# GLA level sums as full-tile matmuls, and the query scaling of the delta rule on VectorE

## The diff under test

For GLA, the four 64-row matmuls per head pair and half tile, of 7 x 64 columns each, become 128-row matmuls over all 128 columns of four levels at a time; the eighth "level", the plain cumulative sum, comes with them, so that the separate matmuls for it and its own exponential fall away. Each of the five units of a pair has its own count of a semaphore, the levels of pair p+2 are issued together behind the outputs of pair p-1, and the copy of the tile's decay goes to the front of `weigh`. In the delta rule, the scaling of the queries moves from GpSimd to VectorE (through `l2_scaled`, shown below the diff), between two parts of the first elimination.

```diff
--- before.py
+++ after.py
@@ -1137,30 +1137,21 @@
 
                 pe.wait_ge(S["gla_zeroed"], 1)
 
-                def near_levels(p, hh):
+                def levels(p):
 
                     d, k, h, j = pair_at(p)
                     c = cms(f"lvl{d}", 8)
-                    at = (h + hh) * P
-                    u = LEVEL_UNITS * p + 2 * hh
-                    if u >= 2:
-                        pe.wait_ge(S["gla_exp"], u - 1)
-                    for i in range(2):
-                        toks = halves(i)
-                        last = mm(psum[:, level_bank(u + i), 0:64 * LEV].rearrange("p (a b) -> p a b", b=64),
-                                  gk[toks, j, d, at:at + P], c[toks, 0:LEV, toks])
-                    last.then_inc(S["gla_lv"], 1)
-
-                def tile_levels(p):
-
-                    d, k, h, j = pair_at(p)
-                    c = cms(f"lvl{d}", 8)
-                    u = LEVEL_UNITS * p + 4
-                    pe.wait_ge(S["gla_exp"], u - 2)
-                    mm(psum[:, level_bank(u), 0:2 * P], beyond[d], gk[:, j, d, h * P:(h + 2) * P])
-                    for hh in range(2):
-                        last = mm(psum[:, level_bank(u), (2 + hh) * P:(3 + hh) * P], gk[:, j, d, (h + hh) * P:(h + hh + 1) * P], c[:, LEV, :])
-                    last.then_inc(S["gla_lv"], 1)
+                    for i in range(LEVEL_UNITS):
+                        u = LEVEL_UNITS * p + i
+                        if u >= 3:
+                            pe.wait_ge(S["gla_exp"], u - 2)
+                        if i < 4:
+                            at = (h + i // 2) * P
+                            last = mm(psum[:, level_bank(u), :], gk[:, j, d, at:at + P],
+                                      c[:, 4 * (i % 2):4 * (i % 2) + 4, :].rearrange("p a b -> p (a b)"))
+                        else:
+                            last = mm(psum[:, level_bank(u), 0:2 * P], beyond[d], gk[:, j, d, h * P:(h + 2) * P])
+                        last.then_inc(S["gla_lv"], 1)
 
                 def scores(p):
 
@@ -1206,19 +1197,14 @@
                                   v0[:, j, h * GLA_DV:(h + 1) * GLA_DV])
                     last.then_inc(S["gla_out"], 1)
 
-                for p in range(2):
-                    for hh in range(2):
-                        near_levels(p, hh)
-                    tile_levels(p)
+                levels(0)
+                levels(1)
                 for p in range(16):
                     scores(p)
-                    if p + 2 < 16:
-                        near_levels(p + 2, 0)
                     if p > 0:
                         outputs(p - 1)
                     if p + 2 < 16:
-                        near_levels(p + 2, 1)
-                        tile_levels(p + 2)
+                        levels(p + 2)
                     if p < 2 * MOD1_EARLY:
                         if p % 2 == 0:
                             mod1_rows(p // 2)
@@ -1690,17 +1676,14 @@
                 def level_exp(p, i):
 
                     u = LEVEL_UNITS * p + i
-                    act.wait_ge(S["gla_lv"], 3 * p + i // 2 + 1)
+                    act.wait_ge(S["gla_lv"], u + 1)
                     if i == 0 and p >= 3:
-                        act.wait_ge(S["gla_scores"], p - 2)
-                    if i == 4 and p >= 3:
                         act.wait_ge(S["gla_out"], p - 2)
                     if i < 4:
-                        o = qk[p % 3][:, 0:LEV, i // 2, halves(i % 2)]
-                        ins = f(o, psum[:, level_bank(u), 0:64 * LEV].rearrange("p (a b) -> p a b", b=64), ACT.Exp, scale=1.0 / GLA_NORM)
+                        o = qk[p % 3][:, 4 * (i % 2):4 * (i % 2) + 4, i // 2]
+                        ins = f(o, psum[:, level_bank(u), :].rearrange("p (a b) -> p a b", b=P), ACT.Exp, scale=1.0 / GLA_NORM)
                     else:
-                        f(kdec0[:, p % 3], psum[:, level_bank(u), 0:2 * P], ACT.Exp, scale=1.0 / GLA_NORM)
-                        ins = f(qk[p % 3][:, LEV].rearrange("p a b -> p (a b)"), psum[:, level_bank(u), 2 * P:4 * P], ACT.Exp, scale=1.0 / GLA_NORM)
+                        ins = f(kdec0[:, p % 3], psum[:, level_bank(u), 0:2 * P], ACT.Exp, scale=1.0 / GLA_NORM)
                     own(ins.then_inc(S["gla_exp"], 1), S["gla_exp"])
 
                 def far_copy(p):
@@ -2180,13 +2163,12 @@
                     e = qk[p % 3]
                     low = (k0, q0)[d][:, j, h0:h0 + 2].rearrange("p h t -> p (h t)")
                     to_high = (-KEYS_AFTER, KEYS_AFTER)[d]
+                    link(copy(tile_decay[:, p % 3], e[:, LEV, :, (P - 1, 0)[d]]))
                     for b in range(LEV):
                         n = 1 << b
                         o = e[:, b].rearrange("p h (k u i) -> p (h k) u i", u=2, i=n)
                         src = bass.AP(low.tensor, low.offset, [low.ap[0], [2 * n, P // n], [to_high + n, 2], [1, n]])
                         tt(o, o, src, ALU.mult)
-                    dve.wait_ge(S["gla_exp"], LEVEL_UNITS * (p + 1))
-                    link(copy(tile_decay[:, p % 3], e[:, LEV, :, (P - 1, 0)[d]]))
                     own(tt(e[:, LEV], e[:, LEV], q0[:, j, h0:h0 + 2], ALU.mult).then_inc(S["gla_qk"], 1), S["gla_qk"])
 
                 def taken(p):
@@ -2372,7 +2354,10 @@
                 eliminate(0, range(31, 24, -1))
                 for nl in range(4):
                     item(1, nl)
-                eliminate(0, range(24, 0, -1))
+                eliminate(0, range(24, 16, -1))
+                dve.wait_ge(S["l2_rs"], 2)
+                l2_scaled(8)
+                eliminate(0, range(16, 0, -1))
                 from_lanes(0)
                 to_lanes(1)
                 eliminate(1, range(31, 0, -1))
@@ -2517,11 +2502,6 @@
                 item(0, 3)
                 for nl in range(4):
                     item(1, nl)
-                pool.wait_ge(S["l2_mul"], 8)
-                pool.wait_ge(S["l2_rs"], 2)
-                for i in range(8, 16):
-                    a = l2_src(i)
-                    tt(a, a, l2_rs(i)).then_inc(S["l2_mul"], 1)
                 pool.wait_ge(S["l2_mul"], 16)
                 own(G_.memset(g_inv[0].rearrange("p a b -> p (a b)"), 0.0).then_inc(S["inv_zeroed"], 1), S["inv_zeroed"])
                 lanes_init(1)
```

## The computation

```python
def gla_scan(q, k, v, gk, s0):            # q,k,gk (b,t,h,dk), v (b,t,h,dv)
    def step(s, inp):
        qc, kc, vc, gc = inp
        gcum = jnp.cumsum(gc, axis=2)
        rel = jnp.exp(jnp.where(tril[:, :, None], gcum[:, :, :, None] - gcum[:, :, None], -jnp.inf))
        att = jnp.einsum('bhld,bhlsd->bhls', qc, rel * kc[:, :, None])
        o = (jnp.einsum('bhls,bhsv->bhlv', att, vc)
             + jnp.einsum('bhld,bhdv->bhlv', qc * jnp.exp(gcum), s))
        glast = gcum[:, :, -1:]
        s = (jnp.exp(glast[:, :, 0])[..., None] * s
             + jnp.einsum('bhld,bhlv->bhdv', kc * jnp.exp(glast - gcum), vc))
        return s, o
...
# odd layer
q = jnp.repeat(l2_normalize(q.reshape(b, t, GDN_QK_HEADS, GDN_DK)) * GDN_DK ** -0.5, rep, axis=2)
```

## Where the time went without the edit

| | before |
|---|---|
| time, median of 3 (us) | 2107.18 (2105.24 to 2110.21) |
| profiled execution, its own time (us) | 2107.18 |
| its span (us) | 2105.4 |
| TensorE (PE) busy | 2022.2 us, 96% |
| VectorE (DVE) busy | 721.9 us, 34% |
| ScalarE (ACT) busy | 573.6 us, 27% |
| GpSimd (POOL) busy | 94.9 us, 5% |
| chain that ended last, by engine | PE 88%, DVE 6%, ACT 4% |

### One profiled run, no edit

How to read it: one execution, slowest core, us unless ns; L and a number is a source line. 1 busy time by engine, 2 the same in 40 slices (tenths; PEclk the granted TensorE clock), 3 DMA queues, 4 the chain that set the end, 5 groups by cost and what they waited for, 6 DMA issues and landing times.

```text
span 2105.4 us, 29636 instructions
## 1 busy us (share of the span) xinstructions
PE 2022.2 (96%) x12548; PEld 1244.8 (59%) x12548; DVE 721.9 (34%) x1433; ACT 573.6 (27%) x1240; POOL 94.9 (5%) x94
## 2 busy tenths in 40 slices
PE   6999999999999999999999999998999997999997
PEld 2444777776664444444444464444775665888886
DVE  2541676204781020000000055555858755010001
ACT  4121113524562020000000042224356788110000
POOL 0000231000000000000000000000211110000000
PEclk9999999999999999999999999999989998999999
DMA  6433100133301112222212122211224110334442
GB/s 272 160 145 126 38 28 33 64 137 121 122 2 60 70 67 73 80 80 80 80 70 73 56 107 80 80 55 66 82 96 169 61 62 1 108 132 159 143 149 90
DMA packets 28001, 193.53 MB, mean 92 GB/s; under 512 B 3004, under 2 KB 4285, under 8 KB 5854
## 3 DMA queue, kind: packets, MB, share of 16 engines
q1 hardware_dynamic: 27826, 191.51, 24.8%
q10 hardware_dynamic: 44, 0.14, 0.0%
HBM read 190.59 MB, written 1.05 MB: 91 GB/s over the span
## 4 chain that ended last, share of the span: by engine, by line
PE 88%; DVE 6%; ACT 4%; issue 1%; DMA 1%; POOL 0%; SPq 0%; DVEq 0%; ACTq 0%; POOLq 0%
PE psum L706 87%; DVE ws_sb L1985 2%; ACT ws_sb L1511 1%; DVE gl_tmp_sb L1985 1%; ACT arena_sb L1511 1%; DVE hT_sb L1988 1%; DMA arena_sb<-w 1%; DVE arena_sb L1985 1%; DVE ws_sb L1988 0%; ACT wide_sb L1511 0%; DVE arena_sb L1994 0%; PE psum L1112 0%; ACT L1511 0%; PE psum L965 0%; ACT hT_sb L1511 0%
## 5 line engine op out<-in xcount | busy, mean ns | idle before, releaser
L706 PE MATMUL psum<-hT_sb,ring_sb 128*128 128x512 f32 (+2 forms) x2272 | 797.9, 512 | 1.9 <-ACT hT_sb L1511 1.9
L706 PEld LDWEIGHTS psum<-hT_sb,ring_sb 128*128 128x128 f32 (+1 forms) x2272 | 427.9, 189 | 364.1 <-issue 339.5
L706 PE MATMUL psum<-arena_sb,ring_sb 128*128 128x512 f32 (+1 forms) x1216 | 397.3, 488 | 5.0 <-DVE small_sb L1991 1.9
L1511 ACT ACTIVATE ws_sb<-psum 128x512 f32<-128x512 f32 (+4 forms) x272 | 142.2, 529 | 752.9 <-PE psum L706 705.3
L706 PEld LDWEIGHTS psum<-arena_sb,ring_sb 128*128 128x128 f32 x1216 | 232.3, 191 | 167.3 <-issue 144.0
L706 PE MATMUL psum<-ring_sb,hT_sb 128*128 128x256 f32 (+3 forms) x1248 | 243.2, 372 | 0.5 <-ACT hT_sb L1511 0.5
L706 PEld LDWEIGHTS psum<-ring_sb,hT_sb 128*128 128x128 f32 (+1 forms) x1248 | 194.1, 176 | 59.2 <-issue 28.3
L1985 DVE TENSOR_TENSOR arena_sb<-ws_sb,psum 128x512 f32<-128x512 f32 (+1 forms) x44 | 24.4, 555 | 414.7 <-PE psum L706 414.7
L1988 DVE SCALAR_TENSOR_TENSOR xT_sb<-psum,mod_sb,xT_sb 128x256 f32<-128x256 f32 x48 | 23.2, 484 | 387.9 <-PE psum L706 387.4
L1511 ACT ACTIVATE wide_sb<-xT_sb 128x512 f32<-128x512 f32 (+1 forms) x40 | 21.8, 544 | 396.2 <-PE psum L706 295.2
L1988 DVE SCALAR_TENSOR_TENSOR ws_sb<-ws_sb,cols_sb 128x512 f32<-128x512 f32 (+1 forms) x176 | 123.8, 703 | 6.3
(11 more groups left out here) (167 smaller groups left out, 1482.0 us busy)
## 6 DMA issues: line engine op xcount, KB each, us to landing
ring_sb<-w SPq DMA_DIRECT2D x146, 1024.0 KB, 4.8
hT_sb<-w SPq DMA_DIRECT2D x16, 1024.0 KB, 4.8
arena_sb<-w SPq DMA_DIRECT2D x8, 1024.0 KB, 17.6
ring_sb<-w SPq DMA_DIRECT2D x8, 768.0 KB, 4.1
xT_sb<-x SPq DMA_DIRECT2D x1, 2048.0 KB, 9.6
const_sb<-consts SPq DMA_DIRECT2D x1, 2048.0 KB, 9.3
y<-xT_sb SPq DMA_DIRECT2D x1, 1024.0 KB, 4.8
ring_sb<-w SPq DMA_DIRECT2D x2, 256.0 KB, 3.8
```

What stands on the lines that cost most here:

```text
L706: return nc.tensor.matmul(o, l, r, start=start, stop=stop)
L1511: return nc.scalar.activation(o, i, func, **kw)
```

## Measured

The kernel now needs 0.58% more time.

| | before | after |
|---|---|---|
| time, median of 10 (us) | 2106.53 (2098.16 to 2110.21) | 2117.02 (2112.43 to 2124.32) |
| profiled execution, its own time (us) | 2107.18 | 2117.31 |
| its span (us) | 2105.4 | 2115.5 |
| ratio to before | | 1.0058 (95%: 1.0045 to 1.0072) |

By the ratio the kernel became slower by 0.58%, which is 12.2 us of 2106.5 (9.5 to 15.2). The two medians in the table differ by 10.5 us; the 27 executions of the changed kernel on record have the median 2118.3.

A forecast was written before the change was run, and what follows sets the result against it. TensorE's matmuls were taken to pace the GLA pair loop, VectorE the stretch ahead of the recurrence. 2107.2 + 16 (GLA) + 3.6 (delta rule) = 2126.8, less about 1 hidden in prologue and tail: 2126 us, range 2119 to 2131.

The forecast's parts named there:

- the loop's term: GLA pair loop: wider level-sum matmuls on TensorE cost 1.0 us more per pair, 16 us for 16 pairs.
- the start: First two pairs of GLA: of their 2 us more, some hides behind ScalarE; a lower clock may take it back.
- the delta rule: Elimination ahead of the recurrence: eight products moved from GpSimd to VectorE add 3.6 us, all reaching the end.
- The strongest way to the other side: GLA pair loop: VectorE sets the pace, wider matmuls fill slack, no slowdown, about 2107 us; chance of same 0.04, faster 0.03.

## Afterwards

### Why the prediction was right in its direction and wrong in its size

**The main cause of the loss** is that the level sums of GLA no longer run side by side. Before, each pair of heads had four sums over 64 rows, one for each head and half of a tile. A head's two sums of 448 columns lie in different halves of the array's rows and overlap: their records start in twos and take 0.96 us together. With nothing changed but 128 rows instead of 64 they took 1.51 us, GLA took 151.7 us instead of 136.9, and a pair took 7.56 us instead of 6.67. The changed kernel, with four 128-row sums of 512 columns for each pair, takes 7.55. TensorE sets the pace in the pair loop, 20 of 20 us busy in each window from 520 to 620 us before as after, and the loop grew by 12.6 us. The Trainium skill, "TensorEngine Tiling (Array Packing)", section "Key Properties", says that tiles of the array work independently, so that loads and matmuls in different tiles run in parallel; the 0.96 against 1.51 us agrees.

**The order of issue is not the cause, though by itself it costs as much.** With narrow sums, moving the first head's sums behind the outputs cost 12 us (2117.9 against 2105.4): TensorE then waits 0.69 us in each pair for an exponential that the outputs had covered. The changed kernel, whose four wide sums have a count each, has no entry for ScalarE among its waits in GLA; with one count for two sums the sums of a pair take 3.58 us instead of 3.44, still without such an entry. Wide sums in the old order took 150.6 us for GLA against 147.8 in the new one, so the old order gives nothing back.

**Step that failed, the loop's term.** The prediction put 1.0 us on each pair, by adding and removing the level matmuls at their pitch. The level sums did grow by 0.99 us (2.97 to 3.96). What it missed is that the 64-row matmuls also delayed their neighbours: the outputs of a pair, unchanged code, took 1.93 us between 64-row sums, 1.83 in the changed kernel and 1.72 between 128-row sums on both sides. So a pair lost 0.88 to 0.89. Thirteen pairs lost this, 11.5 us; the first lost 0.31, as a wait of 0.70 for ScalarE fell away in it, and 0.75 came behind the last sums, where the waits for VectorE grew from 3.9 to 4.4 us. That makes 12.6 instead of the 14.0 that 14 pairs at 1.0 give. The Trainium skill, "TensorEngine Tiling (Array Packing)", section "Key Properties", also says that a change of the tiling mode drains TensorE; the 0.1 us at each such neighbour agrees.

**Step that failed, the start; it is the largest miss.** The first two pairs were put at 2 us more, less about 1 us hidden. The start of GLA became 1.68 us shorter (11.27 to 9.59 us), an error of 2.7 us. Before, two units of sums shared one count, TensorE waited 2.0 and 0.7 us for ScalarE's exponentials there, and the granted clock stood at half from 496 to 502 us. After, each unit has a count, the waits are gone, and the clock is back at full by 498 us. An estimate from these rows: two pairs at 0.99 give +2.0 us, the waits -2.7, and the half clock, with TensorE busy under it for about 3.4 us instead of 5.3, -0.9; together -1.6. The prediction had read the wait for VectorE at the end of GLA, 3.9 us, and left these out; ScalarE was to it only something that could hide work. Longer sums alone don't remove the waits: with 128 rows and the old counts and order they were still 2.0 and 0.7 us, and the start took 12.81 us. With the counts made coarse again in the changed kernel, 1.5 us of waits came back, and the second pair's sums, at full clock in both, took 4.60 us instead of 3.87. The first pair's ran at another clock there, so what the counts are worth in it stays open.

**Right: the delta rule.** The prediction gave 3.6 us for eight products moved into VectorE's elimination chain, all of it reaching the end. The elimination's stretch grew by 3.46 us, and by 3.6 with that move alone (84.75 against 81.14), with TensorE's wait behind it at 6.6 to 6.7 instead of 3.5 us. The recurrence behind it kept its length in that run (233.8 us). In the times this is 2.9 us, ratio 1.0013 (1.0000 to 1.0026).

**Not in the sum: the granted clock.** GLA and the elimination add up to 14.4 us, about 2121 us from 2106.5, which is inside the forecast range; the measured 12.2 us (9.5 to 15.2) and the median of 2117.0 lie lower. In the two profiled executions 3.4 us came back in the recurrence and 1.2 us behind it, in unchanged code: before, the clock stood at 0.57 from 1652 to 1656 us and at 0.74 and 0.83 from 1664 to 1672, after it stood at 1.00 at the same places. Executions at the same mean granted clock show the whole loss, or a little more: at 0.985, ten of the kernel before took 2103.7 to 2107.5 us and eight of the changed one 2119.1 to 2123.2, with means 16 us apart; at 0.989, two and five have means 15 us apart. But over these executions (29 and 27) the changed kernel's clock is 0.002 higher in the mean, and 0.001 goes with about 1.5 us (before, 2110.3 us at 0.982 and 2099.5 at 0.989). That is an estimate of 3 us, which accounts for the gap between 14.4 and the measured loss. With GLA alone changed, on the same chip as the kernel before, the clock was higher too, 0.988 against 0.985 in the median. Part of the higher clock is the start of GLA, above. The rest may go with the later start of the recurrence: in the two profiles with GLA as before, it took 233.8 and 233.9 us, in the six with a longer GLA 230.6 to 232.7. Why is not shown.

**The strongest way to the other side** was that VectorE paces the loop under matmuls that only look busy. It didn't: VectorE was busy 79.6 of 100 us from 520 to 620 us before and 71.1 after, with the same work for each pair. It went along with TensorE.

### What to carry to other kernels

Matmuls that read half of the rows are worth pairing in opposite halves: here a pair of them took 0.96 us instead of 1.51, and a form with fewer and wider matmuls lost that. When a matmul changes from half of the rows to all of them, price its neighbours too. When two kernels differ by less than a per cent, compare executions at the same granted clock. Before reordering work on the engine that sets the pace, ask which wait the work in between covers, and count one unit at a time where the consumer can start on one.

### What the runs showed of the hardware

- Two float32 matmuls of 64 rows and 448 columns in opposite row halves took 0.96 us together, two of 128 rows 1.51: a factor of 1.57, not 2.
- A 256-column matmul took 0.53 us right behind 64-row matmuls and 0.43 behind 128-row ones, with a 128-row matmul next in both.
- The same code of the recurrence took 230.6 to 233.9 us in the profiled executions of the eight kernels, with a mean granted clock over it of 0.97 in the shortest and 0.95 in the longest.
